# W_o's last 512 columns as two blocks of 256 in a two-layer decoder trunk

### Which function is being tuned?

```python
def reference(x, positions, ...):
    for l in range(DEPTH):                       # DEPTH = 2
        h = rms_norm(x, ln1_g[l])
        proj = h @ w_in[l]
        ...                                      # two causal attention branches, oa and of
        ya = merge_heads(oa) @ w_diff_out[l]
        yf = merge_heads(of) @ w_fox_out[l]
        gates = jax.nn.sigmoid(gz)
        g_a, g_f = gates[..., :dm], gates[..., dm:]
        x = x + (g_a * ya + g_f * yf) @ w_o[l]   # w_o[l]: 1024 x 1024

        h2 = rms_norm(x, ln2_g[l]).reshape(b * s, dm)
        y = hierarchical_moe(h2, ...)            # 32 experts, gate and up 1024 x 512, down 512 x 1024
        x = x + y.reshape(b, s, dm)
    return x
```

### Which lines change?

The second W_o chunk (n = 13) is loaded as two blocks of 256 columns. Each block has 2048 elements in each partition, so its raw part, which becomes its low part, and its high part fit into one slot: the first block lies in slot 0, the second in slot 5. The last two groups become four: both tiles with the first block, the first router logits, then both tiles with the second block. A new semaphore `wo_left` says that the first block is used, and the next load into slot 0 waits for it and no more for the fourth group. The matmuls, their number aside (96 of 256 columns for 48 of 512), compute the same.

```diff
@@ -86,7 +86,8 @@
 PLACE_OF = chunk_places()
 BY_HALVES = (0, NP - 1)
 PLACES = list(range(SLOTS)) + ["A", "B", "C", "D"]
-FRONT_FILLS = {m: SLOT_OF.count(m) for m in PLACES}
+FRONT_FILLS = {m: SLOT_OF.count(m) + (m == 5) for m in PLACES}
+LAST_SLOTS = (0, 5)
 LAYER_FILLS = {m: FRONT_FILLS[m] + PLACE_OF.count(m) for m in PLACES}
 QUARTERS = 4
 SPLITS = FRONT * QUARTERS
@@ -321,6 +322,7 @@
         gate_ready, spread_psum, spread_sb = sem("gate_ready"), sem("spread_psum"), sem("spread_sb")
         down_hi_ready = sem("down_hi_ready")
         comb_psum, logits_read, x_saved = sem("comb_psum"), sem("logits_read"), sem("x_saved")
+        wo_left = sem("wo_left")
         x_hi_ready, x_rest_ready, x_mid_ready, x_lo_ready = (sem("x_hi_ready"), sem("x_rest_ready"), sem("x_mid_ready"),
                                                              sem("x_lo_ready"))
         x_back_dve, x_back_act = sem("x_back_dve"), sem("x_back_act")
@@ -436,6 +438,8 @@
                 held = [k for k in range(6 * p + i) if PLACE_OF[k] == m]
                 if held:
                     return pair_used(l * NP + held[-1] // 6, held[-1] % 6)
+                if m == 0:
+                    return wo_left, l + 1
                 if m == "C":
                     return s_psum, l * MAPS + 2 * DIFF + 4
                 if m == "D":
@@ -468,7 +472,11 @@
                     else:
                         h = 512 * (n - W_O)
                         src = of_layer(w_o, l)[:, :, h:h + 512].rearrange("a (c p) n -> p (a c) n", p=P)
-                    if first and n == 0:
+                    if n == FRONT - 1:
+                        for m, at in zip(LAST_SLOTS, (0, 256)):
+                            sp.dma_start(ring[:, m, 0:CHUNK // 2].rearrange("p (c n) -> p c n", c=KD),
+                                         src[:, :, at:at + 256]).then_inc(landed[m], 16)
+                    elif first and n == 0:
                         half = KD // 2
                         sp.dma_start(dst[:, 0:half, :], src[:, 0:half, :]).then_inc(w_first, 16)
                         sp.dma_start(dst[:, half:KD, :], src[:, half:KD, :]).then_inc(landed[SLOT_OF[n]], 16)
@@ -613,6 +621,13 @@
                             act.wait_ge(*front_used(l, before[-1]))
                         elif n == W_O:
                             act.wait_ge(*front_used(l, 9))
+                    if n == FRONT - 1:
+                        m = LAST_SLOTS[q // 2]
+                        if q:
+                            act.wait_ge(landed[m], (l * LAYER_FILLS[m] + 1) * 16)
+                        act.activation(ring_split[:, m, CHUNK // 2:CHUNK], ring[:, m, 0:CHUNK // 2],
+                                       ACT.Copy).then_inc(w_hi, quarters)
+                        return
                     act.activation(part_of(ring_split, HI_SLOT[n], q, quarters), part_of(ring, SLOT_OF[n], q, quarters),
                                    ACT.Copy).then_inc(w_hi, quarters)
 
@@ -836,6 +851,12 @@
                 def split_lo(n, q, quarters):
 
                     dve.wait_ge(w_hi, l * SPLITS + (QUARTERS * n + q + quarters))
+                    if n == FRONT - 1:
+                        m = LAST_SLOTS[q // 2]
+                        dve.tensor_tensor(ring_split[:, m, 0:CHUNK // 2], ring[:, m, 0:CHUNK // 2],
+                                          ring_split[:, m, CHUNK // 2:CHUNK].bitcast(F32),
+                                          ALU.subtract).then_inc(w_lo, quarters)
+                        return
                     dve.tensor_tensor(part_of(ring_split, SLOT_OF[n], q, quarters), part_of(ring, SLOT_OF[n], q, quarters),
                                       part_of(ring_split, HI_SLOT[n], q, quarters).bitcast(F32),
                                       ALU.subtract).then_inc(w_lo, quarters)
@@ -1581,32 +1602,42 @@
                     if h == 1:
                         last.then_inc(logits_psum, 1)
 
-                for g in range(4):
-                    t, h = g % 2, g // 2
-
-                    def before(c):
-
-                        if h == 0 and c % 2 == 0:
-                            pe.wait_ge(merged_lo_ready, l * 4 + (c // 2 + 1))
-                        if c % 4 == 0:
-                            split_done(W_O + h, 2 + c // 2)
-
-                    def midway(c):
-                        if c == KD // 2:
-                            residual_transposes(1, 0) if g == 2 else residual_transposes(0, 1)
-                            if g == 3:
-                                router_logits(1, 0)
-                    m = [(merged_hi[:, c, P * t:P * (t + 1)], merged_lo[:, c, P * t:P * (t + 1)]) for c in range(KD)]
-                    def both_of(c):
-                        before(c)
-                        midway(c)
-                    group3(ps[:, 4 + 2 * t + h, :], list(zip(m, chunk(W_O + h, slice(0, 512)))),
-                           [before, None, both_of, midway][g]).then_inc(wo_psum, 1)
-                    if g == 1:
-                        residual_transposes(0, 0)
-                    if g == 2:
-                        pe.wait_ge(late_in, 16 * LATE)
-                        router_logits(0, 0)
+                def merged(t):
+                    return [(merged_hi[:, c, P * t:P * (t + 1)], merged_lo[:, c, P * t:P * (t + 1)]) for c in range(KD)]
+
+                def last_columns(j):
+
+                    hi, lo = [ring_split[:, LAST_SLOTS[j], at:at + CHUNK // 2].rearrange("p (c n) -> p c n", c=KD)
+                              for at in (CHUNK // 2, 0)]
+                    return [(hi[:, c, :], lo[:, c, :]) for c in range(KD)]
+
+                def first_columns_ready(c):
+                    if c % 2 == 0:
+                        pe.wait_ge(merged_lo_ready, l * 4 + (c // 2 + 1))
+                    if c % 4 == 0:
+                        split_done(W_O, 2 + c // 2)
+
+                def second_tile_midway(c):
+                    if c == KD // 2:
+                        residual_transposes(1, 0)
+
+                def last_midway(c):
+                    if c == KD // 2:
+                        residual_transposes(0, 1)
+                        router_logits(1, 0)
+
+                for t in range(TT):
+                    group3(ps[:, 4 + 2 * t, :], list(zip(merged(t), chunk(W_O, slice(0, 512)))),
+                           None if t else first_columns_ready).then_inc(wo_psum, 1)
+                residual_transposes(0, 0)
+                split_done(W_O + 1, 2)
+                group3(ps[:, 5, 0:256], list(zip(merged(0), last_columns(0))))
+                group3(ps[:, 7, 0:256], list(zip(merged(1), last_columns(0))), second_tile_midway).then_inc(wo_left, 1)
+                pe.wait_ge(late_in, 16 * LATE)
+                router_logits(0, 0)
+                split_done(W_O + 1, 4)
+                group3(ps[:, 5, 256:512], list(zip(merged(0), last_columns(1)))).then_inc(wo_psum, 1)
+                group3(ps[:, 7, 256:512], list(zip(merged(1), last_columns(1))), last_midway).then_inc(wo_psum, 1)
                 router_logits(0, 1)
                 residual_transposes(1, 1)
                 router_logits(1, 1)
```

### Where does the old version spend its time?

The page is one execution under the profiler, slowest core; times in us unless marked ns, Lnnn a source line. Parts: engine busy times, 40 slices in busy tenths (PEclk is TensorE's granted clock), DMA queues, the critical chain, the costliest instruction groups (busy, mean ns, idle before and its releaser), DMA issues.

```text
span 1330.9 us, 18134 instructions
## 1 busy us (share of the span) xinstructions
PE 1273.0 (96%) x7805; PEld 744.3 (56%) x7805; DVE 502.8 (38%) x1020; ACT 314.8 (24%) x510; POOL 71.9 (5%) x59
## 2 busy tenths in 40 slices
PE   7999999999999998999999999999999999999997
PEld 6788996444444443444378899944444444444342
DVE  6968774122112211112189687642211221112111
ACT  5546542101010100100164556320101110100011
POOL 1410003000000000000024000120000000000000
PEclk9999998999999998999999999999999999999999
DMA  8543568999999999999945336789999999999996
GB/s 260 211 160 127 191 257 367 416 426 427 429 426 428 425 428 427 428 427 424 413 174 183 132 122 228 306 369 429 426 428 427 428 426 426 428 428 428 426 423 258
DMA packets 67016, 465.64 MB, mean 350 GB/s; under 512 B 11091, under 2 KB 12149, under 8 KB 39285
## 3 DMA queue, kind: packets, MB, share of 16 engines
q1 hardware_dynamic: 66000, 464.15, 84.7%
q10 hardware_dynamic: 932, 0.28, 0.1%
HBM read 463.37 MB, written 1.05 MB: 349 GB/s over the span
## 4 chain that ended last, share of the span: by engine, by line
PE 65%; DMA 25%; DVE 5%; DVEq 2%; ACT 2%; issue 1%; POOL 1%; SPq 0%; ACTq 0%
PE ps L1643 32%; DMA ring<-in_w_exp_up_dram 14%; PE ps L1344 7%; DMA ring<-in_w_exp_gate_dram 6%; PE ps L1357 6%; PE ps L1359 6%; PE ps L1358 6%; DMA ring<-in_w_exp_down_dram 3%; PE ps L1740 3%; PE ps L1713 2%; DMA ring<-in_w_in_dram 1%; DVE ring_split L839 1%; ACT ring_split L616 1%; PE ps L1700 1%; POOL rstd L550 1%
## 5 line engine op out<-in xcount | busy, mean ns | idle before, releaser
L1643 PE MATMUL ps<-ring,qkd 128*64 128x512 f32 x1216 | 344.3, 602 | 14.0 <-DMA ring<-in_w_exp_gate_dram 9.4
L1643 PEld LDWEIGHTS ps<-ring,qkd 128*64 128x64 f32 x1216 | 111.4, 139 | 150.4 <-issue 150.1
L1357 PE MATMUL ps<-ring_split 128*128 128x256 f32 (+1 forms) x448 | 152.3, 340 | 6.9 <-DVE ring_split L839 5.4
L1643 PE MATMUL ps<-ring,qkT 128*64 128x512 f32 x512 | 155.8, 595 | 0.5 <-DMA ring<-in_w_exp_down_dram 0.5
L1359 PE MATMUL ps<-ring_split 128*128 128x256 f32 (+1 forms) x448 | 147.2, 329 | 0.0
L1358 PE MATMUL ps<-ring_split 128*128 128x256 f32 (+1 forms) x448 | 147.1, 328 | 0.0
L839 DVE TENSOR_TENSOR ring_split<-ring,ring_split 128x2048 fp32r<-128x2048 f32 (+1 forms) x64 | 128.1, 2021 | 7.3 <-ACT ring_split L616 7.2
L1232 DVE SCALAR_TENSOR_TENSOR qkT_split<-ps,slot_gate,qkd_split 128x512 fp32r<-128x512 f32 x64 | 48.1, 751 | 206.8 <-ACT qkd_split L751 206.8
L1198 DVE TENSOR_TENSOR pick<-slot_no,place 128x128 bf16<-128x128 f32 x64 | 15.8, 288 | 251.1 <-PE ps L1344 250.9
L1214 DVE SCALAR_TENSOR_TENSOR qkT<-ps,slot_rstd,qkT 128x512 f32<-128x512 f32 x32 | 36.2, 1131 | 193.1 <-PE ps L1643 193.1
L616 ACT ACTIVATE ring_split<-ring 128x2048 fp32r<-128x2048 f32 (+1 forms) x64 | 106.5, 1692 | 7.5 <-DMA ring<-in_w_in_dram 7.4
(11 more groups left out here) (274 smaller groups left out, 1810.9 us busy)
## 6 DMA issues: line engine op xcount, KB each, us to landing
ring<-in_w_exp_up_dram SPq DMA_DIRECT2D x40, 2048.0 KB, 30.9
ring<-in_w_exp_down_dram SPq DMA_DIRECT2D x40, 2048.0 KB, 30.9
ring<-in_w_exp_gate_dram SPq DMA_DIRECT2D x36, 2048.0 KB, 26.4
ring<-in_w_in_dram SPq DMA_DIRECT2D x19, 2048.0 KB, 8.1
qkT<-in_w_exp_gate_dram SPq DMA_DIRECT2D x8, 2048.0 KB, 27.3
vq<-in_w_exp_gate_dram SPq DMA_DIRECT2D x8, 2048.0 KB, 22.6
gT<-in_w_exp_up_dram SPq DMA_DIRECT2D x6, 2048.0 KB, 22.0
xr_hT<-in_w_exp_up_dram SPq DMA_DIRECT2D x6, 2048.0 KB, 27.2
```

The costliest lines, as they stand in the source:

```text
L1357: mm(out_ap, a_hi, b_hi, start=(i == 0), stop=False)
L1643: last = mm(ps[half, bank, :], a[:, half], b[e], start=(i == 0), stop=(i == len(parts) - 1))
```

### What were the times without the change?

| | before |
|---|---|
| time, median of 3 runs | 1333.84 us (1332.51 to 1337.65) |
| profiled execution: its own time | 1332.67 us |
| its span | 1330.9 us |
| PE busy | 1273.0 us, 96% |
| DVE, ACT, POOL busy | 38%, 24%, 5% |
| DMA, over the span | 465.64 MB, mean 350 GB/s |
| chain that ended last | PE 65%, DMA 25%, DVE 5%, DVEq 2%, ACT 2% |

### Did it help?

Change in run time: +0.36%.

| | before | after |
|---|---|---|
| time, median of 14 runs each, same chips | 1335.20 us (1332.51 to 1338.12) | 1340.42 us (1337.85 to 1343.78) |
| ratio | | 1.0036, 95% interval 1.0025 to 1.0048 |
| profiled execution, its own time | 1332.67 us | 1337.85 us |
| its span | 1330.9 us | 1336.1 us |
| instructions | 18134 | 18328 |

The kernel became 4.8 us slower (0.0036 x 1335.2), within 0.5%, but clear of the noise and above the range given.

The account below looks back on a forecast made before the run. The prediction took the load into slot 1, whose start TensorE sets, to bound each layer, so the early load gains nothing. Only shorter matmuls add, 0.8 to 1 us in all, giving 1334.7 us, range 1330.0 to 1339.0.

Parts of the forecast that it names:

- a hole of the DMA engines: End of W_o: DMA engines run dry, about 4 us lost in each layer; releasing slot 0 some 7 us earlier closes it.
- the shorter matmuls: W_o's 96 matmuls at 0.12 us against 48 at 0.23: 0.4 to 0.5 us more for each layer.
- the early load brings nothing: Slot 1's load, set by TensorE's first up product, sets the layer's end; a first account's 7 to 8 us gain is lost.
- the work on the first tile moves some 3 us later: After W_o: work on the first tile's last columns moves some 3 us later, but its engines idle there; nothing added.
- TensorE's own shift is all that is left: In W_o: only the added matmul time remains as a cost, 0.8 to 1 us in all.
- The way to slower that was named: W_o's last group: later transposes make TensorE wait, the clock falls, router about 3 us later per layer, 1341 us; slower by over 0.5% 0.06.
- The base of 1333.84 us: Time of the kernel before, from three runs, as starting point of the forecast.

### Why was the prediction wrong?

The prediction said that the 7 us earlier load would close a hole of the DMA engines and bring nothing, that only the shorter matmuls would cost, 0.8 to 1 us in all, and gave 1334.7 us, 1330 to 1339. The kernel took 1340.42 us against 1335.20, 4.8 us more by the ratio.

The main cause is the number of instructions. 48 matmuls of 512 columns became 96 of 256 in each layer, which on TensorE is 96 instructions more (a weight load and a matmul for each; the page counts 7901 of both where it counted 7805, for two layers). Between the layers TensorE jumps over a block of code that isn't used here, the body of `pe.If(most > CAP)`. In the changed kernel it then ran four transposes and stood still for 3.2 us with nothing to wait for. From its last matmul ahead of the jump to its first product behind it 7.42 us passed, where the kernel before needed 4.68: that is 2.7 us. In the kernel before, 96 tiny matmul instructions in idle places of the first layer alone brought such a stall, 2.7 us of idle time, after the same fourth transpose, and 0.23% (0.10 to 0.36%); in the changed kernel 160 instructions more, 256 together, took it away (4.71 us) and brought the ratio from 1.0036 to 1.0013 (1.0002 to 1.0025). So the traces give the stall 2.7 of the 4.8 us and the times 3.1, and the times are the weaker witness: their intervals touch, and with 224 instructions in all, where TensorE stood still for 5.2 us, the ratio was 1.0022 (1.0012 to 1.0033), no higher than with the shorter stall.

How it works is inferred, and the inference fits all traces of the study. With a shift of 96 instructions (the kernel before with the tiny matmuls, the changed kernel, and two variants of it) TensorE goes on 5.2 to 5.3 us after its last matmul ahead of the jump, wherever that lies in time; with 224 (one kernel) it stands at the jump's target itself and goes on after 5.20 us; with 0 or 256 there is no stall. So one piece of code seems to come some 5.2 us after the jump, and the shift says how far TensorE gets without it. The profile has a queue of instructions, q8, in which in the kernel before 64 packets carried 1.05 MB, 16 KB each. In each of the eight traces one such packet stands 2.4 to 2.8 us behind the last matmul ahead of the jump (at 672.3 us in the changed kernel), and in the five with a stall TensorE goes on 2.6 to 2.8 us behind that packet. Where there is no stall the packet is there too, and TensorE still has code to run. The Trainium skill, "Runtime: NRT & Kernel Launch", section "Instruction fetch mechanics", says that instructions are refilled in blocks of 16 KiB (256 instructions), and that a taken branch to a target outside the current window of two pages forces a fetch of the target's page before execution goes on. The trace agrees in the size of the packets and in the return at a shift of 256; that form of stall, at the target itself, is the one with 224, while with 96 what is missing would be the block behind the target's. The DMA engines are full with weights at this time (387 GB/s from 664 to 669 us in the changed kernel); whether the 5.2 us come from these loads wasn't tried.

Point by point:

- That the early load brings nothing was right. With slot 0 released late again, and all else as changed, the ratio was 1.0033 (1.0020 to 1.0045) against 1.0036. The load into slot 0 went out 7.0 us earlier (205.30 against 212.33), but the load into slot 1, which waits for TensorE's first up product, went out 1.31 us later (239.00 against 237.69), and from it to the last matmul of the kernel 429.8 us pass in both second layers (429.85 and 429.78). The DMA engines had lost some 4 us at 210 us and another 0.9 at 238 to 241; now they lost 4 us at 231 to 241 us.
- That a matmul of 256 columns costs 0.12 us and one of 512 0.23, 0.4 to 0.5 us more for each layer, was right: 0.40 and 0.42 us more from W_o's first matmul to the add of its last result (25.28 and 25.68 us in the first layer). This also leaves nothing for a wait on W_o's loads with shorter rows.
- That the work on the first tile moves some 3 us later, beside engines that idle, and costs nothing: this step failed, as the smaller error. The add to tile 0's last columns moved by 4.5 us, from 204.57 to 209.07 us, and GpSimd's pair of subtractions, of which the second is for these columns, from 210.4 to 213.0 us, beside VectorE's sum of squares for tile 1, which then took 2.26 us in place of 1.23 in the first layer and 1.43 in the second; the router waits for it. GpSimd idled, but not beside an idle VectorE. With tile 0 completed first it took 1.23 us again and the gather followed W_o's end 1.05 us sooner. The Trainium skill, "GPSIMD Engine Reference", section "Key points", says that GpSimd shares its SBUF interfaces with VectorE, with contention where a VectorE instruction has two SBUF inputs, as this one has; the trace agrees, with 1.03 us. In the total time this 1 us couldn't be shown: the kernels with tile 0 first had ratios of 1.0027 and 1.0016, with intervals that overlap those without (1.0036 and 1.0013).
- That TensorE's own shift is all that is left: this is the step that put the time outside the range. The sum counted the columns' time of the added matmuls and not their place in the instruction stream; the term that it lacked measured 2.7 us.
- The way to slower that was named, a fall of the clock in W_o's last group, didn't happen: the granted clock is 1.00 from 205 to 216 us in the changed kernel.
- The base of 1333.84 us, of three runs, was low: 14 runs gave 1335.20. It made the miss larger by 1.4 us, but the ratio alone refutes the sum: 0.8 to 1 us would be at most 1.0008, and the interval begins at 1.0025.

Of 4.8 us, 2.7 to 3.1 are the stall and 0.8 the shorter matmuls (W_o's own 0.40 and 0.42). For the remaining 0.9 to 1.3 us the collision is a candidate, with 1.0 us in the first layer and 0.1 in the second by the traces (the first gather follows W_o's last add by 11.95 and 11.02 us, and by 10.90 and 10.89 with tile 0 first), but the times do not show it, and the spread of the clock is as large.

### What carries over to other kernels?

Before you value an earlier transfer, follow the queue to the first load that waits for something that you don't move: if the transfer engines already run dry there, the gain ends there. Splitting matmuls or any unrolled loop moves all code behind it; where an engine jumps between stages, look at the first instructions behind the jump for idle time without a releaser ("issue"), and shift the code before you blame the change. One shift isn't enough: here 128 more instructions left a stall and 160 more took it away. "Its engine idles there" isn't enough for work that is moved: look at what the other engines do in that moment.

### What did the runs show of the hardware?

- Behind a jump TensorE can stand still with nothing to wait for: it went on 5.20 to 5.31 us after its last matmul ahead of the jump in five kernels, with stalls of 2.7 to 3.3 us (code shifted by 96 instructions) and 5.2 us (by 224), and there was none with 0 and 256.
- VectorE's sum of squares over 128 x 1024 took 1.23 us alone and 2.25 to 2.26 us where GpSimd's second subtraction started within 0.02 us of it; in the second layer of the changed kernel GpSimd's pair of subtractions grew from 2.28 to 3.25 us, and the sum of squares took 1.43.
- The granted clock fell to 0.5 (1.2 GHz) for some microseconds in each router stage of every trace, but not at the same place. Where it fell in the copy of x into the sums, which waits anyway, it cost little (at most 0.65 us: in the kernel before the first gather followed W_o's last add by 11.57 us with the copy at the lower clock from 216 us on, and by 10.92 with it at full clock); where it fell in the first gather, the load into C followed the gather by 8.05 to 8.09 us in place of 6.46 or 6.47. Both forms occurred with equal code up to there, so 1.6 us a layer of the spread between executions is this.
